# Work by token tiles ahead of a gather stage, and rotations on Pool in a two-block transformer kernel

**Profiler page.** The page is one execution under the profiler, slowest core; times in us unless marked ns, Lnnn a source line. Parts: engine busy times, 40 slices in busy tenths (PEclk is TensorE's granted clock), DMA queues, the critical chain, the costliest instruction groups (busy, mean ns, idle before and its releaser), DMA issues. The chain is left out here.

```text
span 1931.7 us, 17844 instructions
## 1 busy us (share of the span) xinstructions
PE 1531.7 (79%) x6339; PEld 1018.8 (53%) x6339; DVE 1154.2 (60%) x2067; ACT 613.0 (32%) x957; POOL 594.0 (31%) x591
## 2 busy tenths in 40 slices
PE   5999989965958667777666758686899967769997
PEld 3454476733823223333322323363898855659985
DVE  4335058534736777667777675695675457646743
ACT  1796352110121122221214241102443334334432
POOL 0100000000547777777777777051000004000000
PEclk8999997676979888888887888799899978679998
DMA  9122234311789999999999999303455443125551
GB/s 354 44 87 88 99 114 153 115 66 46 256 276 364 409 409 409 405 409 405 366 391 381 406 390 371 131 1 111 153 190 182 157 140 108 38 87 162 187 195 45
DMA packets 155999, 420.20 MB, mean 218 GB/s; under 512 B 19100, under 2 KB 19964, under 8 KB 155912
## 3 DMA queue, kind: packets, MB, share of 16 engines
q0 software_dynamic: 73728, 268.47, 35.8%
q1 hardware_dynamic: 71576, 140.84, 21.5%
q10 hardware_dynamic: 10608, 9.77, 1.6%
HBM read 417.98 MB, written 1.05 MB: 217 GB/s over the span
## 5 line engine op out<-in xcount | busy, mean ns | idle before, releaser
L688 PE MATMUL bank<-arena 128*128 128x512 f32 (+7 forms) x1768 | 470.2, 439 | 135.5 <-ACT arena L1506 98.1
L688 PEld LDWEIGHTS bank<-arena 128*128 128x128 f32 (+2 forms) x1768 | 290.0, 218 | 318.8 <-issue 198.8
L688 PE MATMUL bank<-ring,arena 128*128 128x512 f32 x736 | 338.3, 620 | 106.8 <-ACT arena L1506 75.7
L636 POOL DMA_INDIRECT arena<-in_peer_u,arena x144 | 156.1, 1084 | 486.2 <-DVE arena L2238 441.5
L688 PEld LDWEIGHTS bank<-ring,arena 128*128 128x128 f32 x736 | 146.2, 200 | 294.4 <-issue 235.9
L1825 DVE TENSOR_TENSOR w_split<-ring,w_split 128x2048 fp32r<-128x2048 f32 (+1 forms) x78 | 175.7, 2252 | 186.5 <-ACT w_split L1670 185.8
L1825 DVE TENSOR_TENSOR arena<-arena 128x512 f32<-128x512 f32 (+8 forms) x244 | 189.1, 785 | 78.1 <-ACT arena L1388 39.8
L2248 DVE SCALAR_TENSOR_TENSOR arena<-arena 128x1024 f32<-128x1024 f32 x144 | 174.8, 1226 | 80.9 <-DMA arena<-in_peer_u,arena 77.1
L1670 ACT ACTIVATE w_split<-ring 128x2048 fp32r<-128x2048 f32 (+1 forms) x78 | 146.5, 1878 | 192.7 <-PE bank L688 187.9
L688 PE MATMUL bank<-x_high,w_split 128*128 128x256 f32 x1024 | 188.9, 287 | 3.9 <-DVE x_low L1825 3.9
L688 PE MATMUL bank<-arena,ring 128*128 128x256 f32 (+1 forms) x608 | 177.0, 450 | 9.8 <-issue 6.6
(11 more groups left out here) (256 smaller groups left out, 1403.3 us busy)
## 6 DMA issues: line engine op xcount, KB each, us to landing
ring<-in_mlp_w SPq DMA_DIRECT2D x64, 1024.0 KB, 5.3
ring<-in_w_ada SPq DMA_DIRECT2D x24, 1024.0 KB, 7.5
ring<-in_w_in SPq DMA_DIRECT2D x16, 1024.0 KB, 7.6
ring<-in_peer_w_query SPq DMA_DIRECT2D x8, 1024.0 KB, 6.4
ring<-in_att_w_in SPq DMA_DIRECT2D x8, 1024.0 KB, 5.2
ring<-in_w_out SPq DMA_DIRECT2D x4, 1024.0 KB, 6.2
arena<-in_norm_g ACTq DMA_DIRECT2D x8, 512.0 KB, 4.6
ring<-in_att_w_out SPq DMA_DIRECT2D x4, 1024.0 KB, 5.0
```

The lines of the kernel that those rows point to most:

```text
L636: pool.indirect_dma_start(out=gath[g % GSLOTS], out_offset=None, in_=A["peer_u" if part == "u" else "peer_v"][0], in_offset=bass.IndirectO ...
L688: return nc.tensor.matmul(o, lhsT, rhs, start=first, stop=last)
```

**Starting point.**

| what | us or share |
|---|---|
| median of 3 runs | 1929.78 (1911.9 to 1941.84) |
| profiled execution, device time | 1933.49 |
| span of the profiled execution | 1931.7 |
| granted TensorE clock, mean | 0.874 |
| PE, DVE, ACT, POOL busy | 79%, 60%, 32%, 31% |
| HBM traffic over the span | 217 GB/s |
| indirect gathers (software DMA queue) | 268.47 MB |

**Computes.**

```python
def token_mixer(...):
    ...
    out_a_l = head_rms_merge(a_l, hg_gain) * silu(pl[4])
    out_b_l = from_col_major(head_rms_merge(b_l, gla_gain), rows) * silu(pl[8])
    return ..., concatenate([out_a_l, out_b_l])

x = layer_norm(ALPHA * x + g1_l * (mix_l @ w_out[i]), ln_gamma[i, 0], ln_beta[i, 0])
y_l = peer(modulate(x, sh2_l, sc2_l), peer_w_query[i], ...)

def block(t):                                   # peer, 128 tokens
    q = (t @ w_query).reshape(128, 8, 2, 128)
    s1, s2 = q[:, :, 0] @ k1.T, q[:, :, 1] @ k2.T
    v1, i1 = top_k(s1, 16); v2, i2 = top_k(s2, 16)
    top_s, pos = top_k(all sums v1 + v2, 16)
    idx = the pair's i1 * 128 + i2
    g = softmax(top_s)
    act = gelu(einsum('thkd,td->thk', expert_u[idx], t))
    return einsum('thk,thkd->td', g * act, expert_v[idx])

def dsa_mixer(h, w_in, w_out):                  # attention of the second block
    q, k, v, qi, ki, wi = split(h @ w_in)
    q, k, qi, ki = rope(q), rope(k), rope(qi), rope(ki)
    score = relu(qi @ ki.T) weighted by wi; keep the 64 best causal keys of each query
    p = softmax(q @ k.T * scale, kept keys only)
    return (p @ v) @ w_out
```

**Change tried.** The mixer output is finished, normalised and turned in quarters (a tile and half of the heads), in the order of `MIX_ORDER`; ScalarE squares it and Pool multiplies the gains into the gates. The product with `w_out`, both norms, `wq0` and its scores are done tile by tile, `wq3` comes after the first group of gathers, and the gathers use their 18 slots in another order. The sync engine issues the loads of the second norm's rows and of the state-space parameters. In attention Pool rotates all query heads and makes the low parts of three weight tiles; ScalarE copies the turned probabilities of tile 0; TensorE takes the values by quarters of the heads. The diff, cut to its core (`mix_scaled`, `mixer_added` and the like hold the operations of before, for one quarter or one tile):

```diff
+MIX_ORDER = ((0, 0), (0, 1), (1, 1), (1, 0))
...
+        slot_at = [g if g < 10 else g - 10 if g < 16 else (6 + (g - 16) % 18) if (g - 16) % 18 < 4 else
+                   (g - 16) % 18 - 4 if (g - 16) % 18 < 10 else (g - 16) % 18 for g in range(len(fetches))]
+        slot_turn = [slot_at[:g].count(slot_at[g]) for g in range(len(fetches))]
+        slot_last = [max([m for m in range(g) if slot_at[m] == slot_at[g]], default=None) for g in range(len(fetches))]
...
+        def wait_low(eng, q):
+
+            if pool_split0 <= q < pool_split0 + 3:
+                eng.wait_ge(pool_low, q - pool_split0 + 1)
+            else:
+                eng.wait_ge(w_low, q + 1 - (3 if q >= pool_split0 else 0))
...
+                    sp.wait_ge(tok_ready, tok_no["h2"] + 2)
+                    for i, rows in enumerate((A["ln_gamma"][0], A["ln_beta"][0])):
+                        sp.dma_start(row_a[:, i, :], rows[1:2, :].to_broadcast([P, D])).then_inc(load_rows, 16)
+                    s5_loads(sp)
...
+            pool.wait_ge(load_gain, 32)
+            for g, name in enumerate(("hg", "gg")):
+                for t in range(TT):
+                    wait_read_out(pool, jobs[name] + t)
+                    z = gate_out[:, t, WIDE * g:WIDE * (g + 1)].rearrange("p (h c) -> p h c", h=4)
+                    mark(pool, pool.tensor_tensor(z, z, gain[:, g:g + 1, :].to_broadcast([P, 4, P]), ALU.mult), gained)
...
-                if g < GSLOTS:
-                    if g in (GSLOTS - 8, GSLOTS - 4):
-                        wait_bank_full(pool, jobs[f"wq{1 + (g - GSLOTS + 8) // 4}"] + 1)
-                else:
+                if slot_last[g] is not None:
                     wait_slot_free(pool, g)
+                elif slot_at[g] in (10, 14):
+                    wait_bank_full(pool, jobs[f"wq{1 + (slot_at[g] - 10) // 4}"] + 1)
                 t, c = q // PEER_HEADS, TOPK * (q % PEER_HEADS) + s
                 pool.indirect_dma_start(
-                    out=gath[g % GSLOTS], out_offset=None, in_=A["peer_u" if part == "u" else "peer_v"][0],
+                    out=gath[slot_at[g]], out_offset=None, in_=A["peer_u" if part == "u" else "peer_v"][0],
                     in_offset=bass.IndirectOffsetOnAxis(ap=rows_i[:, t, c:c + 1], axis=0),
-                ).then_inc(gathered[g % GSLOTS], 16)
+                ).then_inc(gathered[slot_at[g]], 16)
...
-            for t in range(TT):
-                wait_read_out(pool, jobs["att0"] + t)
-                pool_rope(t, 0, 8, [roped[:, t, 0:8, :]])
+            for n in range(2):
+                for t in range(TT):
+                    wait_read_out(pool, jobs[f"att{n}"] + t)
+                    pool_rope(t, 512 * n, 8, [roped[:, t, 8 * n:8 * n + 8, :]])
             for t in range(TT):
                 pool.wait_ge(keep_ready, t + 1)
                 pool.affine_select(out=keep[:, t, seen(t)], in_=keep[:, t, seen(t)], compare_op=ALU.is_ge, fill=NEG,
                                    base=t * P, pattern=[[-1, P * (t + 1)]], channel_multiplier=1).then_inc(keep_causal, 1)
...
+            q1 = split_no[tile_no["att_out0"]]
+            for q in range(q1, q1 + 3):
+                pool.wait_ge(w_high, q + 1)
+                w = w_split[q % SPLIT_SLOTS]
+                mark(pool, pool.tensor_tensor(w[:, 1], wtile(tile_of_split[q]), w[:, 0].bitcast(F32), ALU.subtract), pool_low)
...
+            turn_mix(0)
+            wait_read_out(pe, jobs["T_mix"])
+            mix_out(0, list(range(HALF)))
+            turn_mix(1)
+            turn_mix(2)
+            wait_read_out(pe, jobs["T_mix"] + 1)
+            wait_read_out(pe, jobs["T_mix"] + 3)
+            mix_out(0, list(range(HALF, KC)))
+            turn_mix(3)
+            wait_read_out(pe, jobs["T_mix"] + 2)
+            mix_out(1, list(range(KC)))
...
+                query(0)
+                query(1)
+                query(2)
+                key_scores(0)
+                query(3)
+                key_scores(1)
+            pe_queries(pe, 1)
+            pe_queries(pe, 2)
...
+                if q == 0:
+                    pe_queries(pe, 3)
...
+            mix_squares(0)
+            mix_squares(1)
+            norm_sqrt(act, "head0", 1.0 / P)
+            mix_squares(2)
+            norm_sqrt(act, "head1", 1.0 / P)
+            mix_squares(3)
+            mix_transposed(0)
+            norm_sqrt(act, "head2", 1.0 / P)
...
         def act_gather(act):
 
             act_soft(act, 0)
-            load_row_pair(act, row_a, A["ln_gamma"][0][1:2, :], A["ln_beta"][0][1:2, :], load_rows)
-            act_s5_loads(act)
             act_soft(act, 1)
             for q in range(GROUPS):
                 act_gelu(act, q)
                 act_diagonals(act, q)
+                if q == 0:
+                    act_queries(act, 3)
...
+            def first_probs_out(g):
+                turned_out(turned_job(0, g, 0), pT[0][:, 0, 4 * g:4 * g + 4, :])
+
+            for g in range(4):
+                exponentials(0, g)
+            exponentials(1, 0)
+            first_probs_out(0)
+            first_probs_out(1)
+            exponentials(1, 1)
+            first_probs_out(2)
+            first_probs_out(3)
+            exponentials(1, 2)
+            exponentials(1, 3)
...
+            mix_stats(0)
+            mix_stats(1)
+            mix_sums(0)
+            mix_stats(2)
+            mix_sums(1)
+            mix_scaled(0)
+            mix_stats(3)
+            mix_sums(2)
+            mix_scaled(1)
+            mix_sums(3)
+            mix_scaled(2)
+            mix_scaled(3)
...
-            scaled_norm("post1", 32)
+            mixer_added(0)
             for n in range(4, 12):
                 wait_read_out(dve, jobs[f"adab{n}"])
-            layer_stats([x_lat[:, t, :] for t in range(TT)])
-            invert_std("mod2")
-            for t in range(TT):
-                do(normalized(h2[:, t, :], x_lat[:, t, :], t))
-                do(tt(h2[:, t, :], h2[:, t, :], mods[:, 2, :], ALU.mult))
-                mark(dve, tt(h2[:, t, :], h2[:, t, :], mods[:, 1, :], ALU.add), tok_ready)
+            modulated_rows(0)
+            mixer_added(1)
...
             choose(0, 0)
+            modulated_rows(1)
             choose(0, 1)
...
                         if b == 0:
                             do(ins)
                     mark(dve, ins, rel_used)
-                if t == 0:
-                    split_low(q0 + 9)
+            split_low(q0 + 9)
             kept_keys(0)
-            split_low(q1)
             kept_keys(1)
-            for t in range(TT):
-                wait_read_out(dve, jobs["att1"] + t)
-            rope_pairs(512, 8, [(roped[:, :, 8:16, :], 0, 8)])
-            split_low(q1 + 1)
-            split_low(q1 + 2)
-            for t in range(TT):
-                dve.wait_ge(keep_causal, t + 1)
-                for k in range(4):
-                    logits(t, k)
-                    if t == 1 and k in (1, 2):
-                        turned_probs(0, 2 * k - 2)
-                        turned_probs(0, 2 * k - 1)
+            dve.wait_ge(keep_causal, 1)
+            for k in range(4):
+                logits(0, k)
+            dve.wait_ge(keep_causal, 2)
+            for k in range(4):
+                logits(1, k)
             attended(0)
-            for g in range(4):
-                turned_probs(1, g)
+            turned_probs(1, 0)
+            turned_probs(1, 1)
+            turned_probs(1, 2)
+            turned_probs(1, 3)
             attended(1)
```

More of the change, by code:

```diff
@@ L340, in build @@
         tok_no, at = {}, 0
[L341 removed]
+        for n, c in [("in", 4), ("mix", 4), ("h2", 2), ("ssm", 2), ("mlp0", 2), ("att", 2), ("mlp1", 2)]:
             tok_no[n] = at
@@ L359, in build @@
             alloc(f"adab{lv + 5}", 1)
-        for name, n in [("o", 4), ("T_mix", 4), ("out", 4), ("T_h2", 4), ("keys", 1)] + [
-                        x for n in range(4) for x in ((f"wq{n}", 2), (f"skey{n}", 2))]:
+        for name, n in [("o", 4), ("T_mix", 4), ("out", 4), ("T_h2", 4), ("keys", 1), ("wq0t0", 2), ("skey0t0", 2),
+                        ("wq0t1", 2), ("skey0t1", 2), ("wq1", 2), ("skey1", 2), ("wq2", 2), ("skey2", 2),
+                        ("y_experts0", 2), ("wq3", 2), ("skey3", 2), ("y_experts1", 2)]:
             alloc(name, n)
-        for t in range(TT):
-            alloc(f"y_experts{t}", 2)
-        others = [b for b in range(BANKS) if b not in bank_of[-4:]]
+        kept = [bank_of[jobs[f"y_experts{t}"] + n] for t in range(TT) for n in range(2)]
+        others = [b for b in range(BANKS) if b not in kept]
         for name, n in [("s5p", 1), ("CT", 2), ("BT", 8)]:
@@ L378, in build @@
         for name, n in [("ssm_out", 4), ("T_mlp0", 4), ("mlp0a", 32), ("mlp0b", 4), ("T_att", 4),
[3 rows of a table removed]
[3 rows of a table added]
                         ("mlp1b", 4)]:
-            alloc(name, n)
+            held = bank_of[-2:] if name == "idx" else []
```

(80 more changed lines are left out.)

329 lines of the change are left out of this document (196 added, 133 removed), and 6 rows, old and new, of the table others.

**Outcome.** Run time went down by 2.7%.

The changed kernel took 1875.47 us (median of 4 runs, 1870.38 to 1892.76) against 1934.93 us before (4 runs, 1911.9 to 1941.84): a ratio of 0.9732, 95% interval 0.9686 to 0.9778. The two profiled executions have spans of 1868.6 and 1931.7 us, 63.1 us apart.

The account below looks back on a forecast made before the run. The prediction took the expert stage as bound by transfers and attention as held by VectorE's rotation and splits. Its terms, 38 - 4 + 15 = 49 us off 1930, gave 1881 us, range 1855 to 1907.

Parts of the forecast that it names:

- 34 from the stage of the expert gathers: Expert stage: 38 us from an earlier first gather, less 4 for the last query block between two groups.
- 15 from attention: Attention: minus 11 for rotation and splits on Pool, 4 more for probability copies on ScalarE and values by quarters.
- What counts is when the first gather starts: Expert stage: transfer-bound, so first gather's start and slots' return count; the 38 us lead is passed on whole.
- both shifts equal: Expert stage: the first expert weights come about as much earlier as the first gather, 38 us.
- Minus 20 for the norms under the product: Ahead of the first gather: norms of tile 0 run under the output product of tile 1, minus 20 us.
- minus 10 for narrow query blocks ahead of the first scores: Ahead of the first gather: only three narrow query blocks stand before the first scores, minus 10 us.
- About 8 for the mixer output by quarters: Ahead of the first gather: mixer output turned and squared by quarters gives about 8 us more.
- 4 us off for the fourth query block between two groups: Expert stage, TensorE: the last query block now stands between two groups, taking 4 us off the gain.
- Nothing for the slot order: Expert gathers: the new slot order keeps the same distance of 18 between uses, so no gain.
- Minus 11 for work moved from VectorE to Pool: Attention, ahead of the logits: VectorE's rotation and last two weight splits fall off the path, minus 11 us.
- Minus 4 by guess for copies on ScalarE and values by quarters: Attention: probability copies moved to ScalarE and values taken by quarters, a guessed gain of 4 us.
- The way to the other side that the forecast named: Gathers and attention: fewer free slots, hole grows by whole lead, logits 15 us later; about 1945 us, slower chance 0.04.

**Why the prediction was right, and where its steps were not.**

The forecast was 1881 us, 49 us off 1930: 34 from the stage of the expert gathers and 15 from attention. Measured were 1875.5 us, 59.5 less than the 1934.9 of the kernel before; in the two traces the gather stage ends 47.8 us earlier, and attention brings 14.5. The main cause is that TensorE and ScalarE reach the expert row sums earlier, those sums on TensorE that add up the gathered `v` rows and give their slots back: the second group's row sums begin at 555.78 instead of 596.09 us, 40.3 earlier, and the stage, from there on held by transfers at some 400 GB/s, ends 47.8 us earlier. With the parameter loads put back on ScalarE the second group's row sums came 10.2 us later and the stage ended 8.4 later. Of two kernels that both take the norms and queries of both tiles ahead of the first choice, the one that kept VectorE from the norms until the product was done had them 17.7 us later and ended the stage 17.4 later.

- **"What counts is when the first gather starts" failed.** It starts 49.3 us earlier in the changed kernel. With both tiles' norms and queries put ahead of the first choice it started 24.1 us later, and the stage ended 2.1 us earlier instead of later. Only 34 gathers fit before rows must come back from the first group; a head start beyond that is spent waiting at gathers 30 and 34 (3.8 and 7.1 us). The forecast did name the return of slots too, but made both shifts equal and took the price from the start.
- **Minus 20 for the norms under the product and minus 10 for narrow query blocks ahead of the first scores did not reach the row sums.** At the first gather they came out as 20.2 us (from the product's end to the turns 20.23 before, 0.06 after) and 17.1 (from the turns to the first gather 36.35 before, 19.24 after). On the way to the row sums, which counts, both together brought 10.0 us instead of 30: from the product's end to the second query block it took 46.7 us before and 36.7 after, as the second tile's norms and queries still stand there. The overlap of norms and product does matter: without it, with both tiles ahead of the first choice, the stage ended 17.4 us later. But that kernel waited 28.1 us for the norms where the kernel before waited 20.2, so the 17.4 are no measure of the gain over it.
- **About 8 for the mixer output by quarters was too small.** Between TensorE's last product ahead of the mixer output's turns and the output product lay 19.9 us before and 3.5 after; the output product itself, cut up, took 35.1 instead of 30.3 us. Net 12 us by the traces; no run took this part back.
- **The parameter loads had no term.** The forecast said only that they leave ScalarE's way. They were in it for 15.7 us before; put back, they held it for 10.1 us, which cost 10.1 us at the first row sums, 8.4 at the end of the stage and 10.1 at the end of the span. This is the term that was missed outright. The Trainium skill, page "DMA: Bandwidth & Descriptors", section "Issuing engines are not separate DMA queues", says that starting DMAs from several engines at once saves only the sequencer's time for the issue. The trace agrees: ScalarE's 15.7 us were saved, while the same issues held the sync engine for 43.8 us.
- **4 us off for the fourth query block between two groups** was no cost in the end: with the block ahead of the first row sums again, these began 16.6 us later, the second group's 2.3 and the end of the stage 1.2 later.
- **Nothing for the slot order** was right as a size: with the old order two early gathers waited 19.0 and 12.0 us, and the stage ended 1.9 us later. The reason given for it was not: the distance between uses is not 18 everywhere, since gathers 10 to 25 take up a slot again after 10. That is what keeps the early gathers from waiting for the ring tiles of the query blocks.
- **Minus 11 for work moved from VectorE to Pool was half right.** With it back on VectorE the first logits came 11.4 us later, as priced, yet the attention output product only 5.1. Pool's three split subtractions (13.7 us in all) held VectorE's small scalings, which took 1.2 to 2.9 us instead of 0.17, and 6.5 us were given back. With the splits alone on VectorE all scalings took 0.17 us. The Trainium skill, page "SBUF — State Buffer", section "Who interferes with whom", states that VectorE and GpSimd share a pair of ports as an exclusive lock, that a `tensor_scalar` may take it and a `tensor_reduce` on this chip never does. The trace agrees, with scalings stretched and the reductions beside them at 0.69 us all the way.
- **Minus 4 by guess for copies on ScalarE and values by quarters was too small.** 9.4 of attention's 14.5 us are left when the Pool part is taken out: the logits no longer have four copies between them (18.8 instead of 21.7 us with Pool out of play), and from the last maximum to the output product it takes 21.1 us instead of 29.1. No run told these two parts from the other edits of the attention order.
- **The way to the other side that the forecast named,** fewer free slots at the new start and so a longer hole, was there in small: an early gather stops sooner (number 30), but the two stops together take 10.9 us, and the one stop before, at gather 34, took 18.1; the hole shrank where it was to grow by the lead. Pool's rotations and splits in a row were to delay the logits by 15 us; they came 9.8 us earlier.

From the two traces the lead at the second group's row sums adds up like this, in us:

| stretch | before | after | gain |
|---|---|---|---|
| to the end of the output product | 441.50 | 429.52 | 12.0 |
| from there to the second query block | 46.7 | 36.7 | 10.0 |
| from there to the first row sums | 71.2 | 38.9 | 32.3 |
| from there to the second group's row sums | 36.6 | 50.7 | -14.0 |
| together | 596.09 | 555.78 | 40.3 |

The third line is the fourth query block (16.6 us), which left this stretch for the next, and the parameter loads (15.7). The other 7.5 of the 47.8 us lie behind the second group's row sums, where the kernel before took 570.0 us and seven traces with changed code 560.3 to 562.5. In its middle the same 128 gathers went at 391 GB/s before and at 395 to 405 in three of the others. None of the parts that I put back brings it back, and of the kernel before there is one trace; this stays open.

So the total came out close because errors cancelled. In the gather stage 20 of the 30 us for norms and narrow queries did not reach the row sums; against that stand 16 for the loads, 4 for the quarters, 7 for the query block and 7.5 left open. In attention 6 too much for Pool stand against 5 too little for the rest. A sum that ends near the measured one does not show that its terms are right.

**What to carry to other kernels.**

In a stage that is bound by transfers through a few slots, find the event that gives the first slots back, and follow its chain (here: query blocks on TensorE, softmax and DMA issues on ScalarE, the second group's row sums); starting transfers earlier than that chain allows only moves the wait. Count DMA issues in an engine's instruction stream as work of that engine, above all of those that sit ahead of a softmax or GELU. Before work goes from VectorE to Pool, look at what VectorE does at the same time: large Pool subtractions beside many tiny VectorE scalings gave back more than half of the gain.

**What the runs showed of the hardware.**

- The issue of one parameter load, `ssm_b_im` (128 KB), held its engine for very different times. On the sync engine it took 22.1 to 23.9 us in three kernels in which gathers were issued beside it (the changed kernel among them, with 391 GB/s moved meanwhile), and 5.9 to 6.2 us in three in which it fell into a pause of the gathers or ahead of the first. On ScalarE it took 8.5 us before and 3.8 us when put back, the first begun 1.5 us before Pool came to a wait of 18.1 us, the second inside such a wait. The issue just before it in the same stream, `ssm_b_re` of the same shape and size, took 0.4 us each time. What the long one waits for the traces do not show. The row of the changed kernel:

```profile
470.66 22.80 SPq L603 DMA_DIRECT2D arena<-in_ssm_b_im  x1
```

- From 300 to 380 us, a stretch in which the changed kernel and its variants are alike, TensorE was busy for 77 to 80 of the 80 us and was granted a clock of 0.71 of full speed in the changed kernel's trace, 0.50 (the 1.2 GHz level for the whole 80 us) in the kernel with the old slot order and 0.79 in that with both tiles first; the output product started at 394.45, 423.21 and 389.47 us. From there to the end of the span these three took 1474.1, 1475.8 and 1472.7 us. One whole-time measurement of such a kernel can't settle a question of 10 us; a place in the trace counted from a fixed event can.
